# A squared-ReLU MLP in split precision: down pass in blocks of 1,024 features, additions on VectorE alone, operand sums made by Pool in the up pass

## The edit

- Down pass: 4 blocks of 1,024 features. Each of the 7 parts of a block is worked in two halves (`jh`), whose products accumulate in one PSUM bank before it is read. 56 parts in all, as before; the ring has 4 slots instead of 6.
- All products are added to `yacc` by VectorE; the ScalarE copies and Pool additions are gone. The residual is loaded straight into `yacc`.
- The sums of the hidden quarters are made by Pool in the up pass, chunk by chunk, and stored beside the quarters; the down pass loads all seven left operands, each through one of four buffers.
- Weight sums stay on Pool, in place, in a double-buffered `wq`.
- In the up pass `p3` of the chunk before comes ahead of `p6`; `c_one` serves two copies, `c_two` has one buffer.
- The last two column units of the cross output alternate by token tile, and the normalized tiles are written in place in `h`.

```diff
-ND = NG // 2
-DOWN = ("p1", "p5", "p6", "p3", "p7", "p2", "p4")
-NSLOT = 6
+ND = NG // 4
+DOWN = ("p1", "p5", "p3", "p6", "p7", "p2", "p4")
+NSLOT = 4
...
+_tail = [x for s in range(2, TT) for x in ((2, s), (3, s - 1))]
+XO_ORDER = [(c, s) for c in range(2) for s in range(TT)] + [(2, 0), (2, 1), (3, 0), *_tail[:2]]
+XO_ORDER += [*_tail[2:], (3, TT - 1)]
...
-        hid_d = dram("hid_d", [ND, P, 4, 4, 256])
+        hid_d = dram("hid_d", [ND, 7, P, 8, 256])
...
+            def hidden_out(m):
+
+                a12, a11, a21, a22 = (sq[m % 2][:, quad, 0:256] for quad in range(4))
+                one, two, four = up_sum
+                pool.wait_ge(s_hid, m + 1)
+                if m >= 1:
+                    pool.wait_ge(s_sumst, 48 * m)
+                pool.tensor_tensor(one, a21, a22, ALU.add).then_inc(s_hsum, 1)
+                pool.wait_ge(s_hsum, 4 * m + 1)
+                pool.tensor_tensor(two, one, a11, ALU.subtract).then_inc(s_hsum, 1)
+                pool.tensor_tensor(a21, a11, a21, ALU.subtract).then_inc(s_hsum, 1)
+                pool.wait_ge(s_hsum, 4 * m + 2)
+                pool.wait_ge(s_o21q, m + 1)
+                pool.tensor_tensor(four, a12, two, ALU.subtract).then_inc(s_hsum, 1)
+                to = hid_d[m // 8]
+                pool.dma_start(to[4][:, m % 8, :], one).then_inc(s_sumst, 16)
+                pool.dma_start(to[5][:, m % 8, :], two).then_inc(s_sumst, 16)
+                pool.wait_ge(s_hsum, 4 * m + 4)
+                pool.dma_start(to[0:4, :, m % 8, :].rearrange("q p t -> p q t"), sq[m % 2][:, :, 0:256])\
+                    .then_inc(s_hidst[m % 2], 16)
+                pool.dma_start(to[6][:, m % 8, :], four).then_inc(s_sumst, 16)
...
-                pool.dma_start(hid_d[m // 4, :, m % 4], sq[m % 2][:, :, 0:256]).then_inc(s_hidst[m % 2], 16)
...
+            load_sample_down(CHUNKS - 1)
+            load_residual(0, 0)
+            load_left(4)
+            load_residual(1, 1)
+            load_left(5)
+            load_residual(0, 1)
+            load_quarter(0, 2)
+            load_residual(1, 0)
+            sp.dma_start(gain_final, a["g_final"].partition_broadcast(P)).then_inc(s_gain, 16)
+            for z in range(6, ZS):
+                n = z // (2 * len(DOWN))
+                if z == 6 or (n >= 1 and z % (2 * len(DOWN)) == 0 and n + 1 < ND):
...
+                    for m in (0, 1, 3, 2):
+                        load_quarter(1 if z == 6 else n + 1, m)
+                load_left(z)
...
-            for n in range(ND):
-                for pair in range(4):
-                    add_copied(n, "p1", pair)
-                if n + 1 < ND:
-                    down_sums(n + 1)
...
+            for n in range(ND):
+                down_sums(n)
...
+            for z in range(ZS - 4):
+                if z + 3 < ZS:
+                    down_lo(z + 3)
+                if z % 2 == 1:
+                    add_products(z)
+            down_lo(ZS - 1)
```

More of the change, by code:

```diff
@@ L214, with up_order @@
-TILE_HALF = {"p1": (0, 0), "p2": (0, 0), "p4": (1, 0), "p5": (1, 1), "p7": (1, 1), "p6": (0, 1), "p3": (0, 1)}
[L215 to L218, removed]
+def up_order(m):
+    return [("p1", m), ("p5", m), ("p4", m - 1), ("p3", m - 1), ("p6", m), ("p2", m), ("p7", m)]
+UP_STEPS = [what for m in range(CHUNKS + 1) for what in up_order(m) if 0 <= what[1] < CHUNKS]
@@ new lines @@
+UP_NO = {what: i for i, what in enumerate(UP_STEPS)}
+_tail = [x for s in range(2, TT) for x in ((2, s), (3, s - 1))]
+XO_ORDER = [(c, s) for c in range(2) for s in range(TT)] + [(2, 0), (2, 1), (3, 0), *_tail[:2]]
+XO_ORDER += [*_tail[2:], (3, TT - 1)]
+XO_NO = {what: i for i, what in enumerate(XO_ORDER)}
+ND = NG // 4
+DOWN = ("p1", "p5", "p3", "p6", "p7", "p2", "p4")
+TAIL = ("p2", "p4")
+ZS = 2 * len(DOWN) * ND
+NSLOT = 4
+DOWN_STEPS = [(n, kind, jh, pair) for n in range(ND) for kind in (DOWN if n < ND - 1 else DOWN[:5])
+              for jh in range(2) for pair in range(4)]
@@ new lines @@
+DOWN_STEPS += [(ND - 1, kind, jh, pair) for pair in range(4) for kind in TAIL for jh in range(2)]
+PD_NO = {step: i for i, step in enumerate(DOWN_STEPS)}
+ADD_NO = {step: i for i, step in enumerate((n, kind, pair) for n, kind, jh, pair in DOWN_STEPS if jh == 1)}
+TILE_HALF = {"p1": (0, 0), "p2": (0, 0), "p4": (1, 0), "p5": (1, 1), "p7": (1, 1), "p6": (0, 1), "p3": (0, 1)}
+DOWN_PARTS = {"p1": (0, 1), "p5": (0, 4), "p3": (3, 6), "p6": (3, 5), "p7": (1, 2), "p2": (2, 0), "p4": (3, 3)}
+DOWN_SUMS = {"p5": 1, "p7": 3, "p6": 5, "p4": 7}
@@ L221, in build, with down_step @@
+def down_step(z):
+    n, rest = divmod(z, 2 * len(DOWN))
+    return n, DOWN[rest // 2], rest % 2
 def build(nc, a, o):
@@ L344, in build @@
         up_raw = [over(f"up_raw{n}", 8192 * n, [P, KD, UC]) for n in range(2)]
-        s_one, s_two = over("s_one", 36864, [P, 4, P]), over("s_two", 38912, [P, 4, P])
+        s_one, s_two = over("s_one", 40960, [P, 4, P]), over("s_two", 43008, [P, 4, P])
         s_four = over("s_four", 62304, [P, 4, P])
@@ L359, in build @@
         xp_hi = [[t[:, r] for r in range(7)] for t in (xp_hi0, xp_hi1)]
[L360 to L366, removed]
+        xp_lo = [[xp_lo0[:, r] for r in range(7)],
+                 [xp_lo1a[:, 0], xp_lo1a[:, 1], *(xp_lo1b[:, r] for r in range(1, 5)), xp_lo1b[:, 0]]]
+        quarter_at = ((0, 159712, 40960, 32768), (24576, 175072, 49152, 189536))
+        wq = [[over(f"wq{n}{m}", at, [P, 4, 512]) for m, at in enumerate(ats)] for n, ats in enumerate(quarter_at)]
+        aq = [over(f"aq{n}", 8192 + 4096 * n, [P, 2, 2, 256]) for n in range(4)]
         yacc = over("yacc", 66528, [P, TT, D])
-        slot_at = ((0, 4096, 8192, 12288), (16384, 20480, 24576, 28672), (32768, 36864, 40960, 45056),
-                   (191456, 195552, 199648, 203744), (175072, 179168, 183264, 187360), (49152, 53248, 57344, 207840))
+        gain_final = over("gain_final", 197728, [P, D])
+        square_out = over("square_out", 201824, [P, 2, D])
+        slot_at = ((110560, 114656, 118752, 122848), (126944, 131040, 135136, 139232), (143328, 147424, 151520, 155616),
+                   (57344, 103392, 167904, 183264))
         dw_hi = [over(f"dw_hi{n}", at[0], [P, 2, 512], F32R) for n, at in enumerate(slot_at)]
@@ L1094, in _, with load_quarter, load_left @@
             for step in range(TT):
-                keep_residual(step, s_h2a if step < 6 else s_h2b)
-            sp.wait_ge(s_tr, TR_3 + 30)
-            load_up(1)
+                keep_residual(step)
             sp.wait_ge(s_xs, XS_3 + TT)
             load_sample_down(0)
+            sp.wait_ge(s_tr, TR_3 + 29)
+            load_up(1)
             sp.wait_ge(s_partlo, 7)
             load_up(2)
+            def load_quarter(n, m):
+                rows = down_rows[n * 1024:(n + 1) * 1024, 512 * (m % 2):512 * (m % 2) + 512]
+                if n >= 1:
+                    sp.wait_ge(s_rows[m], 16 * (ROWS_DOWN[m] + n))
+                sp.dma_start(wq[n % 2][m], rows.rearrange("(j f p) c -> f p j c", j=4, f=2)[m // 2])\
+                    .then_inc(s_rows[m], 16)
+            def load_left(z):
+                n, kind, jh = down_step(z)
+                if z % (2 * len(DOWN)) == 0:
+                    for half in range(2):
+                        sp.wait_ge(s_hidst[half], 16 * 4 * (n + 1))
+                    sp.wait_ge(s_sumst, 48 * 8 * (n + 1))
+                if z >= 4:
+                    sp.wait_ge(s_partlo, PARTS_DOWN + z - 3)
+                dst = aq[z % 4].rearrange("p j h t -> p (j h) t")
+                sp.dma_start(dst, hid_d[n, DOWN_PARTS[kind][1]][:, 4 * jh:4 * jh + 4, :]).then_inc(s_left[z % 4], 16)
             for m in range(3, CHUNKS):
@@ new lines, in _ @@
+                if m == CHUNKS - 3:
+                    sp.wait_ge(s_partlo, 7 * (NG - 1))
+                    load_quarter(0, 0)
+            sp.wait_ge(s_partlo, 7 * NG)
+            load_left(0)
+            load_left(1)
+            sp.wait_ge(s_product, UP_NO["p3", CHUNKS - 2] + 1)
+            load_quarter(0, 1)
+            load_sample_down(CHUNKS - 2)
+            sp.wait_ge(s_product, UP_NO["p7", CHUNKS - 1] + 1)
+            load_left(2)
+            load_left(3)
+            sp.wait_ge(s_product, PRODUCTS_DOWN)
@@ new lines, in _, with load_residual @@
+            load_quarter(0, 3)
+            for step in range(TT - 2, TT):
+                sp.wait_ge(s_h2[step % 2], 16 * (step // 2 + 1))
+            sp.dma_start(yacc[:, PT, :], h2_d[SEQ:TOK, :]).then_inc(s_hback[PT], 16)
+            residual = h2_d[0:SEQ, :].rearrange("(q s p) c -> s p q c", s=2, p=P)
+            def load_residual(side_, half):
+                cs = slice(512 * half, 512 * half + 512)
+                sp.dma_start(yacc[:, side_:PT:2, cs], residual[side_][:, :, cs]).then_inc(s_hback[2 * side_ + half], 16)
@@ new lines, in _ @@
+            load_sample_down(CHUNKS - 1)
[10 more added lines that the diff above has]
+                if z == 6 or (n >= 1 and z % (2 * len(DOWN)) == 0 and n + 1 < ND):
```

(241 more changed lines are left out.)

418 lines of the change are left out of this document (81 added, 337 removed).

## What the kernel has to compute

```python
def sq_relu_mlp(hn, w_up, w_down):
    return jnp.square(jax.nn.relu(hn @ w_up)) @ w_down

hp = hp + cross_attn(rmsnorm(hp, g_cross), mk, mv, w_xq, w_xo)
hp = hp + sq_relu_mlp(rmsnorm(hp, g_mlp), w_up, w_down)
y_prompt = rmsnorm(hp, g_final)
```

## Baseline

| | |
|---|---|
| median of 3 runs | 1873.02 us (1872.72 to 1873.76) |
| the profiled execution | 1874.73 us, span 1872.9 us |
| busy in the span | PE 1676.8, DVE 1164.7, ACT 710.2, POOL 506.9 us |
| up pass, first and last squaring | 1036.4 and 1415.7 us |
| down pass, start of first and last matmul | 1419.1 and 1864.1 us |

### Its profile

How to read it: one execution, slowest core, us unless ns; L and a number is a source line. 1 busy time by engine, 2 the same in 40 slices (tenths; PEclk the granted TensorE clock), 3 DMA queues, 4 the chain that set the end, 5 groups by cost and what they waited for, 6 DMA issues and landing times. The chain is left out here.

```text
span 1872.9 us, 30346 instructions
## 1 busy us (share of the span) xinstructions
PE 1676.8 (90%) x11889; PEld 1537.1 (82%) x11889; DVE 1164.7 (62%) x1900; ACT 710.2 (38%) x1515; POOL 506.9 (27%) x526
## 2 busy tenths in 40 slices
PE   7999999978989999999987999999997687887885
PEld 7998888866889999878987999999996565665663
DVE  6567656656564352343236655566557899899995
ACT  5123353665451130242033444444444343433442
POOL 2123321112221011000023000000002476667773
PEclk9999999989999999999997999999998898988889
DMA  7231332265655062574121343333334233321222
GB/s 241 74 105 56 97 99 66 67 226 205 226 186 177 23 231 100 187 248 165 51 91 33 125 135 125 129 131 123 114 102 157 90 113 112 113 92 53 72 87 101
DMA packets 137572, 230.71 MB, mean 123 GB/s; under 512 B 9512, under 2 KB 94120, under 8 KB 135368
## 3 DMA queue, kind: packets, MB, share of 16 engines
q1 hardware_dynamic: 104904, 169.78, 26.5%
q0 software_dynamic: 12768, 39.07, 5.9%
q10 hardware_dynamic: 19760, 19.92, 3.3%
HBM read 176.44 MB, written 53.22 MB: 123 GB/s over the span
## 5 line engine op out<-in xcount | busy, mean ns | idle before, releaser
L2760 PE MATMUL banks<-w_hi,xt_both 128*128 128x256 f32 x2448 | 463.5, 286 | 12.7 <-DVE xt_both L1983 5.4
L2760 PEld LDWEIGHTS banks<-w_hi,xt_both 128*128 128x128 f32 x2448 | 386.5, 191 | 20.3 <-issue 7.9
L2760 PE MATMUL banks<-w_lo,xt_both 128*128 128x256 f32 x1224 | 344.6, 282 | 0.0
L3326 PE MATMUL banks<-dw_hi,da_hi 128*128 128x512 f32 x448 | 188.7, 421 | 98.7 <-DVE yacc L2635 92.0
L3251 PE MATMUL banks<-xp_hi,wp_hi 128*128 128x288 f32 x896 | 267.1, 298 | 8.2 <-DVE wp_lo L2450 5.7
L3251 PE MATMUL banks<-xp_hi,wp_lo 128*128 128x288 f32 x896 | 267.2, 298 | 0.0
L2760 PEld LDWEIGHTS banks<-w_lo,xt_both 128*128 128x128 f32 x1224 | 233.5, 191 | 0.0
L3326 PEld LDWEIGHTS banks<-dw_hi,da_hi 128*128 128x128 f32 x448 | 91.2, 203 | 127.3 <-DVE da_lo L2611 91.0
L3326 PE MATMUL banks<-dw_lo,da_hi 128*128 128x512 f32 x448 | 184.8, 412 | 0.0
L3326 PE MATMUL banks<-dw_hi,da_lo 128*128 128x512 f32 x448 | 184.4, 412 | 0.0
L3251 PEld LDWEIGHTS banks<-xp_hi,wp_hi 128*128 128x128 f32 x896 | 170.5, 190 | 10.4 <-DVE wp_lo L2450 6.3
(11 more groups left out here) (302 smaller groups left out, 3471.2 us busy)
## 6 DMA issues: line engine op xcount, KB each, us to landing
up_raw<-in_w_up SPq DMA_DIRECT2D x16, 1024.0 KB, 6.8
wd_raw<-in_w_down SPq DMA_DIRECT2D x32, 512.0 KB, 3.3
hid_d<-sq POOLq DMA_DIRECT2D x32, 512.0 KB, 3.8
wq<-in_w_down SPq DMA_DIRECT2D x32, 512.0 KB, 8.5
hq<-hid_d SPq DMA_DIRECT2D x32, 512.0 KB, 8.3
w_raw<-in_w_xkv ACTq DMA_DIRECT2D x8, 1024.0 KB, 6.6
vc_diff<-in_cache_diff_v SPq DMA_DIRECT2D x8, 1024.0 KB, 5.2
w_raw<-in_w_in ACTq DMA_DIRECT2D x7, 1024.0 KB, 5.2
```

Source lines behind the costliest of these rows:

```text
L2760: last = mm(out, xt[:, k, :], w[:, k, :], start=(k == 0 and n == 0), stop=(k == KD - 1 and n == 2))
L3326: last = mm(ps[bank], x[slot][:, j, at, c0:c0 + P], w[slot][:, j, :], start=(kind in ("p1", "p5", "p2") and step == 0), stop=(step == 5), ...
```

## On the chip

Run time went down by 5.2%.

The changed kernel took 1776.51 us in the median of 4 runs (1773.14 to 1777.81), the kernel before 1873.39 us beside it: ratio 0.948, 95% interval 0.9464 to 0.9497. The forecast was 1788 us, 1750 to 1835.

A forecast was written before the change was run, and what follows sets the result against it. The prediction took VectorE, slowed by Pool, to bound the down pass: 445 us become about 300 plus some 60 given back, gaining 85; the up pass loses perhaps 5, the handover may give 5. Forecast 1788 us, 8 in 10 between 1750 and 1835.

The forecast's parts named there:

- VectorE bounds the down pass, slowed by Pool: Down pass, kernel before: VectorE sets the pace, its split subtraction taking 2,098 ns on average beside Pool against 1.21 us undisturbed.
- VectorE near 65 us for a block of 1,024 features, TensorE 74, so TensorE becomes the bound: Down pass, changed kernel: per block VectorE needs near 65 us, TensorE 74 us, so TensorE bounds the pass at about 300 us.
- The allowance for Pool's disturbance: Down pass, changed kernel: VectorE's 53 us of work a block becomes near 65 us because Pool works beside it.
- Some 60 us given back over what TensorE needs: Down pass: some 60 us lost over TensorE's 300 us, to queued loads, late left operands, bank meetings and the clock.
- The start of the pass: Down pass start: it begins behind about 8 MB of queued loads, costing 15 to 20 us.
- The weights queued ahead of left operands: Down pass load queue: the next block's weights are queued ahead of its left operands twice, costing 15 us.
- Addition and product meeting on one bank: Down pass, PSUM: addition and product meet on one bank three times a block, costing 12 us.
- The clock after each gap: Down pass, TensorE: the clock falls after each gap, costing 15 us.
- Pool's sums in the up pass cost 5 us: Up pass, TensorE-bound: Pool's four sums a chunk of 12.5 us cost perhaps 5 us in all.
- The handover may give 5: Handover from the cross output, 3.29 us busy of 10 at its worst: it may give 5 us.
- The way to slower: Up pass: Pool's sums and stores outlast the chunk by 3 us, costing over 95 us, ending near 1885 us; slower 0.05.
- the 85 reckoned: Down pass: net gain of 85 us, from 445 us in the trace to about 300 with some 60 given back.

## Afterwards

### Why the prediction was right

The main cause is that VectorE no longer sets the pace of the down pass, and the larger part of that is Pool's additions, which held VectorE up. In the kernel before, cutting Pool's 80 additions of 512 columns to one column and nothing else took the kernel from 1873 to 1814 us (ratio 0.9691); the weight split fell from 1,988 to 1,290 ns, averaged over the pass. VectorE's operand sums cut alone gave 17 us; with both cut the kernel took 1782.09 us, and the down pass 355.3 us against 444.6. The change itself brought the pass to 367.1 us, with TensorE's wait for additions down from 92.0 to 34.2 us. What its halved number of products leaving PSUM and its loaded residual give by themselves was not tried.

- *VectorE bounds the down pass, slowed by Pool.* Right, by the cut just told. The Trainium skill, SBUF — State Buffer, section Who interferes with whom, says that a VectorE instruction with two SBUF inputs contends with a GpSimd instruction that reads SBUF, and one with at most one SBUF input, outside the 2-port modes, does not. The trace agrees on both: the split (two SBUF inputs) ran between 1,210 and 3,379 ns, the addition with one input from PSUM between 673 and 689 ns.
- *VectorE near 65 us for a block of 1,024 features, TensorE 74, so TensorE becomes the bound.* Right. VectorE's splits and additions sum to 79.4 + 75.2 + 69.8 = 224.4 us, 56 a block; TensorE needs 302 us, 75.5 a block. The allowance for Pool's disturbance was 12 us a block, and only 3 came.
- *Some 60 us given back over what TensorE needs.* The pass took 367.1 us, 65 over 302, so the sum is nearly right. Two of its terms were mis-sized, and half of another had a different cause.
  - The start of the pass, put at 15 to 20 us behind a queue of loads, waited 10.3 and 9.7 us. Only the second lay behind the queue; in the first a split stood behind Pool's weight sums.
  - The weights queued ahead of left operands, put at 15 us, cost 10.4 and 10.5 us in waits. With the loads spread, the pass was 21.7 us shorter, the start's second wait included, and the kernel took 1750.13 us.
  - Addition and product meeting on one bank, put at 12 us for three times a block, does not show so: apart from the waits behind the queue TensorE waited once, 3.5 us, for an addition, and that one stood behind a split slowed by Pool's weight sums.
  - The clock after each gap was put at 15 us. The granted clock fell to 0.55 and 0.74 in the windows of the waits (1410 to 1420 and 1500 to 1520 us). Of the 65 us, 45 are waits and 4 are the 18 products of the sample tokens that fall into the pass; the 16 left are an estimate of what the clock cost.
- *Pool's sums in the up pass cost 5 us.* Not found: the pass from first to last up product became 4.7 us shorter, and a chunk in its middle takes 12.5 us in both kernels. VectorE is disturbed there too (the small subtraction of 64 columns went from 219 to 546 ns), but it was busy only 133.79 of 200 us, and TensorE waited 0.2 us from 1045 us to the end of the pass.
- *The handover may give 5.* This term, for the stretch between the cross output and the up pass, was too small. The first up product came 14.8 us earlier. With the last two column units made one after the other again, and the steps on their tiles moved back with them, the changed kernel took 1790.86 us, 16 us longer, and TensorE's waits around the handover were 18.6 us instead of 8.7. The forecast saw the idle window but did not follow which tile waits for its last column unit.
- *The way to slower,* Pool's chain of sums and stores outlasting a chunk, did not come: Pool waited 210.3 us for the squared outputs over 31 chunks, 6.8 us of each, so with about 12.5 us a chunk the chain left half of the time over.

The total came out 11 us under the forecast of 1788. The down pass and the tail together gave 73 us, 12 less than the 85 reckoned (the pass took 7 more than the 360 forecast, the tail 4 more than before); the handover, the up pass and the change from one pass to the next gave 24 where a net of nothing was reckoned. So the mechanism and the size of the main term were right; that the total came so close is in part luck, since these two misses go opposite ways.

### What to carry to other kernels

Before giving work to Pool to relieve VectorE, add to Pool's price what it costs VectorE: here 80 additions on Pool cost the kernel 58 us. With twice as much accumulated in PSUM before it is read, VectorE makes all the additions itself, 112 of 681 ns where it had 128 of 679 besides Pool's 80. The price depends on who sets the pace: put back where VectorE had idle time, as many additions cost 8 us. When a pass turns from VectorE-bound to TensorE-bound, look next at the order of the load queue: four loads of 1 MB ahead of one operand, at three places, cost the pass 21.7 us and could be spread.

### What the runs showed of the hardware that was not expected

Two Pool subtractions in a row held one VectorE subtraction off for the whole of their time. Timeline of the changed kernel at the start of the down pass (start us, us, engine, instruction):

```profile
1404.38 4.72 POOL L1343 TENSOR_TENSOR wq<-wq,wq 128x1024 f32<-128x1024 f32 x2
1408.92 5.86 DVE L2552 TENSOR_TENSOR dw_lo<-wq,dw_hi 128x1024 fp32r<-128x1024 f32 x1 [5.80 <-ACT da_hi L1381]
1409.06 4.63 POOL L1348 TENSOR_TENSOR wq<-wq,wq 128x1024 f32<-128x1024 f32 x2
```

The split that takes 1.22 us alone lasted 5.86 us, close to 1.22 + 4.63, while Pool kept about 2.3 us an operation. When VectorE started, at 1408.92 us, a Pool subtraction was already running (the second of the first pair, to 1409.10 us). The Trainium skill, SBUF — State Buffer, section Who interferes with whom, says that the order of issue, not the shape of the operations, decides who blocks. The trace agrees as far as VectorE, the later of the two, was the one that waited. It shows besides that VectorE did not get in when that subtraction ended, but only after the two that followed it without a gap.

The two cuts in the kernel before gave 58 and 17 us alone and 90 together: with Pool's additions gone, the cut of the operand sums was worth 32 us, nearly twice what it was worth beside them. Why the two add up to more than their sum was not traced.
